# One operand of the expert dots read from PSUM, and the projections moved to shared PSUM banks

## The edit

The last two of the six banks become one tensor of two banks, `h_now`. ScalarE copies the rows of a block's 128 tokens from `htok` into it (`load_h`), once per block, and the dots read that operand from PSUM from the fourth U step of a block on (`LEAD` is 3); the first three steps read `htok` in SBUF as before. Turned weights and turned sums still use banks 4 and 5, between blocks. The projections alternate between banks 2 and 3, and the gate and norm stages move to banks 0 and 1.

```diff
-        banks = [ctx.enter_context(nc.psum_tensor(f"bank{i}", [P, 512], F32)) for i in range(6)]
+        h_now = ctx.enter_context(nc.psum_tensor("h_now", [P, 2, 512], F32))
+        banks = [ctx.enter_context(nc.psum_tensor(f"bank{i}", [P, 512], F32)) for i in range(4)]
+        banks += [h_now[:, i] for i in range(2)]
...
-                b = bank(name, 4 + j % 2)
+                b = bank(name, 2 + j % 2)
...
-                    b = bank(f"gate{g}.{i}", 1 + i)
+                    b = bank(f"gate{g}.{i}", i)
...
-                    b = bank(f"fms{hf}.{what}", 2)
+                    b = bank(f"fms{hf}.{what}", 0)
...
-                        b = bank(name, 2 + pair % 2)
+                        b = bank(name, pair % 2)
...
                 if j == 0:
                     begin(b)
+                if j == LEAD:
+                    dve.wait_ge(sem["h_loaded"], 2 * (b + 1))
+                h = htok[:, b // TBH % 2, b % TBH] if j < LEAD else h_now[:].rearrange("p a b -> p (a b)")
                 for i in range(PAIR):
                     landed(dve, s, i)
                     u = ring[:, slot_of(s, i)]
                     k = PAIR * j + i
-                    dve.tensor_tensor_reduce(u, u, htok[:, b // TBH % 2, b % TBH], 1.0, 0.0, ALU.mult, ALU.add,
+                    dve.tensor_tensor_reduce(u, u, h, 1.0, 0.0, ALU.mult, ALU.add,
                                              dots[:, b % 2, k:k + 1]).then_inc(sem["dot_ready"], 1)
...
+            def load_h(b):
+
+                if b:
+                    for half, name in enumerate((f"weights{b - 1}", f"sum{b - 2}.1") if b % TBH else
+                                                (f"sum{b - 1}.0", f"sum{b - 1}.1")):
+                        if name in fills:
+                            at, n, _ = fills[name]
+                            act.wait_ge(bank_taken[at], n)
+                else:
+                    htok_bank, n, _ = fills["htok0.3"]
+                    act.wait_ge(bank_taken[htok_bank], n)
+                for half in range(2):
+                    act.activation(banks[4 + half][:, 0:512], htok[:, b // TBH % 2, b % TBH, half * 512:(half + 1) * 512],
+                                   ACT.Copy).then_inc(sem["h_loaded"], 1)
...
                         spread_weights(turn_at[s])
+                        if turn_at[s] % TBH == 0:
+                            load_h(turn_at[s] + 1)
...
+                if r == 0:
+                    load_h(0)
...
                 open_window(q)
+                if q:
+                    load_h(TBH * q)
```

More of the change, by code:

```diff
@@ L87 @@
  rmso_ready rno_ready silu_done o_ready s_free top_ready top_exp route_ready dot_ready w_made v_used w_zeroed idxf_ready vidx_ready
- gelu_ready otok_ready dots_done fgate_abs fgate_soft cum_ready
+ gelu_ready otok_ready h_loaded dots_done fgate_abs fgate_soft cum_ready
  fsq_ready fms_ready frms_ready frn_ready negmax_ready p_ready pn_ready fsig_exp fgated act_chain
```

## The computation

```python
def peer_ffn(h, w_q, sub_keys, u_tab, v_tab):       # per block of 128 tokens
    q = (xb @ w_q).reshape(TB, PH, 2, PEER_DQ // 2)
    s = jnp.einsum('thpd,hpnd->thpn', q, sub_keys)
    ...                                              # top 16 of each half, then of the pairs
    idx = i0 * NK + i1
    gate = jax.nn.softmax(top_s, axis=-1)
    a = jax.nn.gelu(jnp.einsum('td,thkd->thk', xb, u_tab[idx]), approximate=False)
    w = gate * a
    return jnp.einsum('thk,thkd->td', w, v_tab[idx])
```

## The kernel as it stood

| what | value |
|---|---|
| median of 3 runs | 3523.61 us |
| profiled execution, its own time | 3524.07 us |
| span of its trace | 3522.3 us |
| granted TensorE clock, mean | 0.816 of full speed |
| TensorE busy | 2195.0 us (62%) |
| VectorE busy | 2076.2 us (59%) |
| ScalarE busy | 394.5 us (11%) |
| GpSimd busy | 2469.0 us (70%) |
| moved by DMA | 1257.66 MB, mean 357 GB/s |
| dots (L851) | 1024, mean 1223 ns |
| fetches of `u` (L1522) | 1024, mean 1225 ns on GpSimd |
| fetches of `v` (L1522) | 1024, mean 1006 ns on GpSimd |

### One profiled run, no edit

How to read it: one execution, slowest core, us unless ns; L and a number is a source line. 1 busy time by engine, 2 the same in 40 slices (tenths; PEclk the granted TensorE clock), 3 DMA queues, 4 the chain that set the end, 5 groups by cost and what they waited for, 6 DMA issues and landing times. The chain is left out here.

```text
span 3522.3 us, 29485 instructions
## 1 busy us (share of the span) xinstructions
PE 2195.0 (62%) x10056; PEld 1201.6 (34%) x10056; DVE 2076.2 (59%) x4390; ACT 394.5 (11%) x737; POOL 2469.0 (70%) x2117
## 2 busy tenths in 40 slices
PE   5858003687756778798737687799765720372077
PEld 3847002345641167334621176333551100010021
DVE  6864998524879167605789077512879358407900
ACT  2234001101100021101100021111110000000000
POOL 2564367776767778777867778467777777777775
PEclk7979556899879988698969988599788965796599
DMA  8657479899999999999999999699999999999999
GB/s 340 215 209 275 164 247 340 319 415 364 352 413 362 397 344 411 347 419 392 394 376 357 413 354 419 238 367 387 342 408 330 392 369 369 392 420 420 420 420 373
DMA packets 347311, 1257.66 MB, mean 357 GB/s; under 512 B 38416, under 2 KB 40592, under 8 KB 347168
## 3 DMA queue, kind: packets, MB, share of 16 engines
q0 software_dynamic: 294912, 1073.87, 78.3%
q1 hardware_dynamic: 45920, 158.87, 11.8%
q10 hardware_dynamic: 6336, 23.07, 1.9%
HBM read 1253.56 MB, written 2.10 MB: 356 GB/s over the span
## 5 line engine op out<-in xcount | busy, mean ns | idle before, releaser
L1522 POOL DMA_INDIRECT ring<-in_u,idx x1024 | 1254.7, 1225 | 473.2 <-issue 291.0
L851 DVE CUSTOM_DVE_ANT_0 ring<-ring,htok 128x1024 f32<-128x1024 f32 x1024 | 1227.5, 1223 | 607.5 <-DMA ring<-in_u,idx 598.4
L1522 POOL DMA_INDIRECT ring<-in_v,idx_by_k x1024 | 1030.4, 1006 | 382.4 <-issue 260.1
L332 PE MATMUL acc<-ring,spread 128*32 128x512 f32 x4096 | 941.3, 615 | 511.0 <-DMA ring<-in_v,idx_by_k 508.0
L332 PEld LDWEIGHTS acc<-ring,spread 128*32 128x32 f32 x4096 | 219.0, 111 | 1136.8 <-issue 1125.8
L418 PE MATMUL bank<-hT,wring 128*128 128x256 f32 x2048 | 461.9, 388 | 11.3 <-ACT tmp L1329 11.3
L418 PEld LDWEIGHTS bank<-hT,wring 128*128 128x128 f32 x2048 | 398.2, 196 | 77.3 <-issue 21.4
L1174 DVE TENSOR_REDUCE f_nm<-bank 128x1 f32<-128x128 f32 (+3 forms) x64 | 31.3, 491 | 326.3 <-PE bank L648 326.2
L1535 POOL TENSOR_TENSOR ring<-ring,htok 128x1024 f32<-128x1024 f32 x48 | 134.2, 2811 | 123.0 <-DMA ring<-in_mt 122.9
L346 PE MATMUL bank<-const,acts 128*128 128x128 f32 x8 | 3.5, 442 | 253.4 <-DVE acts L858 253.4
L1329 ACT ACTIVATE tmp<-bank 128x256 f32<-128x256 f32 (+3 forms) x212 | 90.7, 437 | 507.5 <-PE bank L418 361.5
(11 more groups left out here) (157 smaller groups left out, 2183.1 us busy)
## 6 DMA issues: line engine op xcount, KB each, us to landing
wring<-in_wt SPq DMA_DIRECT2D x224, 512.0 KB, 6.7
ring<-in_mt SPq DMA_DIRECT2D x68, 512.0 KB, 8.9
ring<-in_mt ACTq DMA_DIRECT2D x44, 512.0 KB, 4.5
ring<-in_u,idx POOLq DMA_INDIRECT x1024, 7.6
ring<-in_v,idx_by_k POOLq DMA_INDIRECT x1024, 7.2
xT<-in_xt SPq DMA_DIRECT2D x1, 2048.0 KB, 8.5
out_xt<-xT SPq DMA_DIRECT2D x2, 1024.0 KB, 10.1
htok<-in_crow SPq DMA_DIRECT2D x1, 512.0 KB, 9.3
```

Source lines behind the costliest of these rows:

```text
L332: mm = pe.matmul(acc[g * QUAD:(g + 1) * QUAD, c], spread[:, g, t * QUAD:(t + 1) * QUAD], ring[:, slot_of(s, i), 512 * c:512 * (c + 1)], st ...
L851: dve.tensor_tensor_reduce(u, u, htok[:, b // TBH % 2, b % TBH], 1.0, 0.0, ALU.mult, ALU.add, dots[:, b % 2, k:k + 1]).then_inc(sem["dot_r ...
L1522: pool.indirect_dma_start(ring[:, slot_of(s, i)], None, table, bass.IndirectOffsetOnAxis(ap=rows, axis=0))\
```

## Timing with the edit

Change in run time: -2.2%.

The changed kernel takes 3442.35 us, the median of 3 runs (3441.7 to 3447.09), against 3523.61 us: 0.9776 of before, with a 95% interval of 0.9753 to 0.98. The span of its trace is 3440.2 us, 82.1 us shorter.

A forecast was written before the change was run, and what follows sets the result against it. GpSimd's row fetches, one per 1.245 us, were taken to set the pace through most of the kernel. Gains of 85 and 23 us against 10 us of costs gave 3523.6 - 108 + 10 = about 3425 us, range 3335 to 3500.

The forecast's parts named there:

- The mechanism: a dot with two SBUF operands holds a path that GpSimd's fetch issue needs: Beside VectorE's back-to-back dots, GpSimd gets into SBUF only between dots, so an issue takes 1.99 us instead of 0.94.
- All of the stretch of the `u` fetches ends: If the second SBUF operand holds the path, moving one dot operand to PSUM ends the lengthening of GpSimd's issues.
- The last window gives back 23 us: From 2860 to 3020 us, 110 issues took the time of 137; this 23 us of stretch was counted as gain.
- Of the 291 us of stretch between 560 and 2850 us, a quarter to a third, 85 us, comes back: GpSimd busy 1665.6 us against 1374 for 1459 issues; VectorE, TensorE's order and memory take over, leaving some 85 us gain.
- The stretch before 560 us gains nothing: The kernel's start was claimed to be bound by VectorE's routing, so the change would gain nothing there.
- A PSUM operand makes a dot 0.06 us longer: Allowance per dot, from a 128-element residual step taking 0.339 us against 0.14; dots of 1.2 us stay under GpSimd's 1.245.
- 10 us for copies, waits and shared banks: Costs: 5 us for eight copies to PSUM and new windows' waits for them, another 5 for projections sharing banks.

## Review

### Why the prediction held, and where its terms were off

The main cause of the measured 81 us is shown. With the one line put back that makes the dots read the tokens' rows from SBUF, and all else of the change kept, the kernel took 3522.4 us against 3519.4 us of before on the same chip, and GpSimd's mean issue of a `u` fetch went back from 945 to 1229 ns. So the gain comes from taking the dots' second operand out of SBUF; the rest of the change is worth nothing within an interval from 7 us less to 12 us more.

- **The mechanism: a dot with two SBUF operands holds a path that GpSimd's fetch issue needs.** Right. The issue beside back-to-back dots took 1.99 us before and 0.94 us after. A dot whose second operand was a single repeated SBUF column stretched it to the same 1.99 us, so the presence of the operand decides, and not how many different bytes it holds. The Trainium skill, page "SBUF — State Buffer", section "Who interferes with whom", has the rule: a VectorE instruction with two SBUF inputs contends with a GpSimd instruction that reads SBUF, and one with at most one SBUF input, outside the two-port modes, does not. Both halves agree with these traces (1.99 and 0.94 us).
- **All of the stretch of the `u` fetches ends.** Right: 1024 issues now take 967.3 us, against 1024 x 0.942 = 964.6 (0.942 us is the median issue before).
- **The last window gives back 23 us.** Right in the measured 23.7 us. From its start to its 128th dot it took 178.9 us before and 155.2 us after, which is 125 issues at 1.245 us. With the SBUF operand put back that took 170.2 us, so 15 to 24 us of this is the operand's, depending on which trace is taken. One figure of the working was off: 110 issues were said to take the time of 137, but 160 us at 1.245 us each is the time of 128.5. The 23 us stand all the same, as 126.8 us busy less 110 x 0.942.
- **Of the 291 us of stretch between 560 and 2850 us, a quarter to a third, 85 us, comes back.** This is the term that was mis-sized: windows 1 to 3 gave 47.9 us. The stretching of the issues was removed in full. The prediction named what would take over (VectorE, TensorE's woven order, memory at 373 GB/s against 420), but its share of a quarter to a third was worked out from none of them. In the stretch that opens window 2, where the mixer runs beside the dots of one block, GpSimd lost 55 us of busy time and the stretch 10 us (232 to 222 us, 376 to 393 GB/s). VectorE's wait for rows there fell only from 34.5 to 25.6 us, and GpSimd then waited 81.3 us for dots to free slots. With fetches of half the bytes that wait for rows was gone, the stretch took 196 us and the three windows 133 us less. With dots of half the length the wait for rows grew to 74.9 us, the stretch took 218 us and the windows 44 us less. So the next limit, the arrival of rows, lay only some 4% below the one removed (222 against 232 us). What holds that stretch at 196 us when the bytes are halved, 24 us above its 136 issues and their gaps, was not isolated: in-order work of TensorE (busy 174 of the 196 us) and VectorE (170) is the candidate, argued and not shown.
- **The stretch before 560 us gains nothing.** Wrong by a little: it gained 8 us (581.5 to 573.3 us; 584.4 us with the SBUF operand back). VectorE is busy nearly throughout there (167 of the 173 us from 400 to 573 us after the change), and halving the dots' length took off 27.5 us.
- **A PSUM operand makes a dot 0.06 us longer.** Wrong, harmlessly: 1217 ns against 1223. The estimate was drawn from a 128-element residual step. That is another instruction, and the dots show that its extra time can't be taken as the price of the PSUM operand.
- **10 us for copies, waits and shared banks.** Not visible: the kernel with all of them and the SBUF operand was at 1.0007 of before (0.998 to 1.0035), so a cost of up to 12 us stays possible.

Sum of the terms as measured: 25.9 + 47.9 + 8.3 = 82.1 us of the span, where the prediction had 108 less 10. The forecast of 3425 us was 17 us too low. That it came so near is in part luck: the windows gave 37 us less than forecast, and 21 us of this was made up by the start (8 us, forecast as nothing), by costs of 10 us that did not show, and by 3 us more from the last window.

### What to carry to other kernels

When GpSimd issues DMAs beside VectorE, compare the length of one issue while VectorE runs two-operand SBUF instructions with its length while VectorE is idle (here 1.99 and 0.94 us); if it stretches, try one operand in PSUM, which cost the 1024-element dots here nothing. Before counting the whole stretch as gain, sum the engine's busy time and gaps over each stretch, read how long its consumer waits for arrivals, and look for the limit just below: here 55 us of work taken off GpSimd bought 10 us, because VectorE was waiting for rows before and after. Only in the last window, where no mixer or routing runs, did the gain come about in full.

### What the runs showed of the hardware

The holding isn't special to the dots. The routing still reads both its inputs from SBUF after the change, and the fetches of `v` beside it show the same thing. Timeline, GpSimd and VectorE, in window 1 after (PE's and ACT's rows left out):

```profile
1061.49 2.29 DVE L1112 TENSOR_TENSOR tmp<-tmp,const 128x2048 f32<-128x2048 f32 x1
1062.18 2.41 POOL L1550 DMA_INDIRECT ring<-in_v,idx_by_k  x1 [0.30 <-issue]
1063.82 2.29 DVE L1116 TENSOR_TENSOR tmp<-tmp 128x2048 f32<-128x2048 f32 x1
1064.90 2.02 POOL L1550 DMA_INDIRECT ring<-in_v,idx_by_k  x1 [0.30 <-issue]
1066.14 2.29 DVE L1118 TENSOR_REDUCE tmp<-tmp 128x128 f32<-128x2048 f32 x1
1067.22 0.94 POOL L1550 DMA_INDIRECT ring<-in_v,idx_by_k  x1 [0.30 <-PE acc L336]
...
1068.86 2.29 DVE L1112 TENSOR_TENSOR tmp<-tmp,const 128x2048 f32<-128x2048 f32 x1
1069.71 2.25 POOL L1550 DMA_INDIRECT ring<-in_v,idx_by_k  x1 [0.30 <-PE acc L336]
```

Beside a `TENSOR_TENSOR` with two SBUF inputs an issue takes 2.02 to 2.41 us; beside a `TENSOR_REDUCE` over the same 2048 elements, equally long at 2.29 us but with one input, 0.94 us. These are part of the 47 us by which 1024 issues of `v` (1011.5 us) still exceed 1024 x 0.942. In the same section of the page "SBUF — State Buffer" the Trainium skill relates a probe in which `tensor_tensor` did not hold up a DMA. It infers as the reason that this instruction takes only the read side of the pair of ports that VectorE and GpSimd share, and that making descriptors needs the write side. These rows differ: here `TENSOR_TENSOR` does hold up the issue. The fetches are indirect and take their row numbers from SBUF, which would fit the page's own rule on instructions that read SBUF; no run here separates that reading from the making of descriptors.

That one repeated column holds the path as fully as 1024 different elements (3515 us and 1.99 us per issue) was open beforehand. So was that a 1024-element dot reading two banks of PSUM is no slower than one reading SBUF alone, 1217 ns against 1226 ns for those of the same kernel that still read SBUF.
